# Tile 1's inverse deviation moved from GpSimd to ScalarE, and the sample-state pieces spread over more blocks of an MLP product

**Profile.** How to read it: one execution, slowest core, us unless ns; L and a number is a source line. 1 busy time by engine, 2 the same in 40 slices (tenths; PEclk the granted TensorE clock), 3 DMA queues, 4 the chain that set the end, 5 groups by cost and what they waited for, 6 DMA issues and landing times.

```text
span 2792.6 us, 67593 instructions; the slowest of 8 cores (2767.6 to 2792.6 us)
## 1 busy us (share of the span) xinstructions
PE 2307.9 (83%) x28766; PEld 1525.2 (55%) x28766; DVE 1389.9 (50%) x2469; ACT 1055.3 (38%) x2083; POOL 521.2 (19%) x481
## 2 busy tenths in 40 slices
PE   6959997666888895999776688989689978668899
PEld 4726653466265673565456625566456645663566
DVE  5844257455446454525655544646353474454521
ACT  3443144355331334424435533114442344553321
POOL 1140012211214103100231121410300033112100
PEclk9979998798699997999889869999889988886999
DMA  8678134800295561831680028646264067102721
GB/s 152 94 113 133 31 51 82 133 4 4 46 136 97 140 91 16 121 61 18 104 137 4 4 46 126 106 104 122 31 102 82 16 106 113 28 4 48 110 31 43
DMA packets 173383, 208.74 MB, mean 75 GB/s; under 512 B 12412, under 2 KB 138364, under 8 KB 172163
## 3 DMA queue, kind: packets, MB, share of 16 engines
q0 software_dynamic: 151312, 170.40, 40.9%
q1 hardware_dynamic: 21779, 34.01, 4.1%
HBM read 353.51 MB, written 16.61 MB: 133 GB/s over the span
## 4 chain that ended last, share of the span: by engine, by line
PE 66%; DVE 11%; issue 8%; DMA 6%; ACT 6%; POOL 3%; SPq 1%; DVEq 0%; ACTq 0%; POOLq 0%
PE pp L613 15%; PE pp L629 13%; PE pp L824 9%; PE pp L472 4%; PE pp L440 4%; POOL AR L2476 3%; DMA ring<-w_in 3%; PE pp L1084 2%; PE pp L731 2%; PE pp L768 2%; DMA AR<-swkv 2%; PE pp L753 1%; PE pp L1164 1%; PE pp L739 1%; PE pp L380 1%
## 5 line engine op out<-in xcount | busy, mean ns | idle before, releaser
L613 PE MATMUL pp<-AR,ring 128*128 128x320 bf16 (+2 forms) x3072 | 465.4, 315 | 20.1 <-DMA ring<-w_in 17.9
L629 PE MATMUL pp<-AR 128*128 128x384 bf16 (+2 forms) x3072 | 475.1, 314 | 0.0
L824 PE MATMUL pp<-AR 64*64 64x64 bf16 x13200 | 314.9, 205 | 163.1 <-issue 110.8
L613 PEld LDWEIGHTS pp<-AR,ring 128*128 128x128 bf16 x3072 | 303.1, 99 | 181.9 <-issue 30.0
L824 PEld LDWEIGHTS pp<-AR 64*64 64x64 bf16 x13200 | 290.7, 121 | 183.8 <-issue 181.7
L629 PEld LDWEIGHTS pp<-AR 128*128 128x128 bf16 x3072 | 302.4, 99 | 157.5
L1917 DVE TENSOR_TENSOR AR<-pp,AR 128x320 bf16<-128x320 f32 (+2 forms) x384 | 199.7, 521 | 267.5 <-ACT AR L1360 267.1
L1208 ACT ACTIVATE sq<-hT 128x384 bf16<-128x384 f32 (+2 forms) x240 | 109.8, 489 | 514.4 <-DVE hT L1923 416.0
L1360 ACT ACTIVATE AR<-pp 128x320 f32<-128x320 f32 (+2 forms) x384 | 177.4, 462 | 305.7 <-PE pp L613 275.4
L2164 DVE TENSOR_TENSOR AR<-pp,AR 128x512 bf16<-128x512 f32 x165 | 111.2, 689 | 178.5 <-PE pp L824 175.4
L1923 DVE TENSOR_TENSOR hT<-pp,hT 128x384 f32<-128x384 f32 (+2 forms) x96 | 49.9, 519 | 271.4 <-PE pp L629 271.1
(11 more groups left out here) (294 smaller groups left out, 3554.7 us busy)
## 6 DMA issues: line engine op xcount, KB each, us to landing
AR<-w_out POOLq DMA_DIRECT2D x48, 1024.0 KB, 18.6
ring<-w_in POOLq DMA_DIRECT2D x48, 1024.0 KB, 12.7
ring<-w_pw POOLq DMA_DIRECT2D x24, 512.0 KB, 10.7
ring<-w_k POOLq DMA_DIRECT2D x12, 1024.0 KB, 9.6
ring<-w_r POOLq DMA_DIRECT2D x12, 1024.0 KB, 10.8
ring<-w_v POOLq DMA_DIRECT2D x12, 1024.0 KB, 9.6
AR<-xp SPq DMA_DIRECT2D x15, 512.0 KB, 6.7
y_p<-AR SPq DMA_DIRECT2D x15, 512.0 KB, 12.5
```

Of the source, the lines that this page charges most:

```text
L613: m = e.matmul(ps[b][:, 0:n], wt[:, k, fi * 128:(fi + 1) * 128], hnb[:, k, c0:c0 + n], k == 0, k == 7)
L629: m = e.matmul(ps[b][:, 0:n], wo[:, f, o * 128:(o + 1) * 128], hid[t][:, f, 0:n], f == 0, f == 31)
L824: m = e.matmul(ps[bank][q, j * 64:(j + 1) * 64], l[q, j, :], r[q, j, :], pi == 0, pi == len(pairs) - 1)
```

**Old kernel.**

| | before |
| --- | --- |
| median of 3 runs | 2794.43 us (2782.72 to 2801.46) |
| the profiled execution's own time | 2794.28 us |
| its span on the slowest core | 2792.6 us (other cores from 2767.6) |
| TensorE busy | 2307.9 us, 83% of the span |
| VectorE busy | 1389.9 us, 50% |
| ScalarE busy | 1055.3 us, 38% |
| GpSimd busy | 521.2 us, 19% |
| GpSimd's L2476 (power -0.5, 128x160) | 3 of them, 78.0 us, mean 25,996 ns |
| L2476's share of the chain that ended last | 3% |
| L380, TensorE idle before it | 55.3 us, of it 52.5 us for ScalarE's L1208 |

**Task.**

```python
# layer 0: Conformer convolution, layer 1: RWKV-7; each followed by an MLP
c = depthwise_conv(glu(h @ w_pw1 + b_pw1)) + b_dw
mu = mean(c, -1); var = mean(square(c - mu), -1)            # over 1024 channels
cn = (c - mu) * rsqrt(var + LN_EPS) * ln_g + ln_b
h = h + silu(cn) @ w_pw2 + b_pw2
h = h + square(relu(rmsnorm(h) @ w_in)) @ w_out             # D_FF = 4096

def _wkv7_step(S, inp):                                     # one step for each sample
    sa = jnp.einsum('bhvk,bhk->bhv', S, -kk_t)
    S = S * w_t + sa[..., None] * (kk_t * a_t) + v_t[..., None] * k_t
    y = jnp.einsum('bhvk,bhk->bhv', S, r_t)
```

**Modification.** ScalarE makes tile 1's inverse deviation, as it already makes tile 0's, by logarithm and exponential, with a load of the table set that holds both ahead of them and a load of Silu's set after. VectorE's addition of LN_EPS and GpSimd's power go. VectorE makes tile 0's residual sums in pairs, two of them ahead of tile 1's first slice. The state pieces, until now one to each of the first eight blocks, start at blocks 0, 1, 3, 5, 6, 8, 10 and 11 of the product, and each ends one block later; the end of the samples' output moves from block 8 to block 12 and from block 10 to 14, and its ScalarE part from behind tile 0's sum of squares to block 12. The function that ScalarE now calls for tile 1 as well is

```diff
--- before.py
+++ after.py
@@ -181,7 +181,6 @@
     wD = sb("wD", [128, 8, 2, 32], BF16)
     aD = sb("aD", [128, 8, 2, 3], F32)
     blk1 = sb("blk1", [128, 128], BF16)
-    mhalf = sb("mhalf", [128, 1], F32)
     identf = sb("identf", [128, 128], F32)
     identb = sb("identb", [128, 128], BF16)
     onesb = sb("onesb", [128, 128], BF16)
@@ -1330,6 +1329,9 @@
                     evict(15)
                 if k == 3:
                     stats(1)
+            table(SET_LE)
+            rstd(1)
+            table(SET_SI)
             for k in range(9):
                 if k < 8:
                     silu(1, k)
@@ -1362,11 +1364,11 @@
                 for o in range(8):
                     w.wait_ge(*at("m2_res", g, l, t * 8 + o))
                     nrm_sq(q1 + 1, g, t, o, *T[t])
+                    if l == 1 and g == 1 and t == 1 and o == 4:
+                        sample_stat()
                     if l == 0 and t == 1:
                         h16(g, 0, o)
                 nrm_rs(q1 + 1, g, t, T[t][1])
-                if l == 1 and g == 1 and t == 0:
-                    sample_stat()
 
         def sample_stat():
             w.wait_ge(*at("ssd.ss_var"))
@@ -1676,7 +1678,6 @@
             w.on(e.memset(Sst[:], 0.0))
             w.on(e.memset(Sbf[:], 0.0)).then_inc(*sig("kd.k_S"))
             w.on(e.memset(gtail[:], 0.0))
-            w.on(e.memset(mhalf[:], -0.5))
             w.on(e.memset(blk1[:], 0.0)).then_inc(*sig("kd.k_b0"))
             w.on(e.memset(cD, 0.0)).then_inc(*sig("kd.k_cD"))
             w.wait_ge(*at("kd.k_b0"))
@@ -1831,7 +1832,7 @@
                     w.wait_ge(*at("c_si", g, 0, 6 + k))
                 h = n // 2
                 w.on(e.tensor_tensor(two_q(lt1[:, k % 2, 0:n]), two_q(cbuf[:, k, c0:c0 + n]), lmean[:, t, 0:h].unsqueeze(1).to_broadcast([128, 2, h]), ALU.subtract)).then_inc(*sig("cld.c_t0", g, t, k))
-                w.wait_ge(*at("cla.c_rstd" if t == 0 else "cp.c_rstd", g, t))
+                w.wait_ge(*at("cla.c_rstd", g, t))
                 w.wait_ge(*at("cld.c_t0", g, t, k))
                 w.on(e.tensor_tensor(two_q(lt1[:, k % 2, 0:n]), two_q(lt1[:, k % 2, 0:n]), lrstd[:, t, 0:h].unsqueeze(1).to_broadcast([128, 2, h]), ALU.mult)).then_inc(*sig("cld.c_t1", g, t, k))
 
@@ -1879,23 +1880,23 @@
                     csum(15)
                 if k == 5:
                     var(1)
-            w.wait_ge(*at("cld.c_var", g, 1))
-            w.on(e.tensor_scalar(lrstd[:, 1, 0:160], lrstd[:, 1, 0:160], LN_EPS, None, ALU.add)).then_inc(*sig("cld.c_veps", g))
+            res(0, 0)
+            res(0, 1)
             norm(1, 0)
             norm(1, 1)
-            for o in range(4):
-                res(0, o)
+            res(0, 2)
+            res(0, 3)
             norm(1, 2)
             norm(1, 3)
             h_ev(1, 1)
             res(0, 4)
+            res(0, 5)
             norm(1, 4)
-            res(0, 5)
+            res(0, 6)
+            res(0, 7)
             norm(1, 5)
             h_ev(1, 3)
-            res(0, 6)
             norm(1, 6)
-            res(0, 7)
             norm(1, 7)
             h_ev(1, 5)
             h_ev(1, 7)
@@ -1923,14 +1924,16 @@
                     w.on(e.tensor_tensor(hT[:, o, c0:c0 + n], ps[(64 + m_) % 6][:, 0:n], hT[:, o, c0:c0 + n], ALU.add)).then_inc(*sig("m2_res", g, l, m_))
                     if l == 0 and t == 1:
                         mix(g, 0, o)
-                    if l == 1 and g < 2 and m_ < 9:
-                        if m_ < 8:
-                            sample_a(8 * g + m_)
-                        if m_ >= 1:
-                            sample_b(8 * g + m_ - 1)
-                    if l == 1 and g == 1 and m_ == 8:
+                    if l == 1 and g < 2:
+                        for i in range(8):
+                            if m_ == (0, 1, 3, 5, 6, 8, 10, 11)[i] + 1:
+                                sample_b(8 * g + i)
+                        for i in range(8):
+                            if m_ == (0, 1, 3, 5, 6, 8, 10, 11)[i]:
+                                sample_a(8 * g + i)
+                    if l == 1 and g == 1 and m_ == 12:
                         sample_end()
-                    if l == 1 and g == 1 and m_ == 10:
+                    if l == 1 and g == 1 and m_ == 14:
                         sample_out()
             if l == 0:
                 hl(g, 0)
@@ -2472,8 +2475,6 @@
                 load_wo(g, 0, q)
             for i in range(6 if g == 0 else 3, 7):
                 load(g, i)
-            w.wait_ge(*at("cld.c_veps", g))
-            e.tensor_tensor(out=lrstd[:, 1, 0:160], in0=lrstd[:, 1, 0:160], in1=mhalf[:].to_broadcast([128, 160]), op=ALU.pow).then_inc(*sig("cp.c_rstd", g, 1))
             w.wait_ge(*at("c_si", g, 1, 7))
             w.wait_ge(*at("c_bk", g, 1, 7))
             load_wo(g, 0, 0)
```

**Estimate beforehand.** The prediction took TensorE to carry the kernel, idling behind GpSimd's power in the convolution and VectorE's state pieces in layer 1's MLP product: 2794 - 66 - 28 + 3 = 2703 us, range 2683 to 2732.

**Effect.** Change in run time: -3.5%.

The changed kernel took 2693.71 us (median of 4 runs, 2692.4 to 2697.96) beside 2791.76 us for the kernel before: a ratio of 0.9651 with a 95% interval of 0.9616 to 0.9686, or 98 us less. The page of the changed kernel is that of core 4, with a span of 2690.8 us; its lines are numbered one lower at TensorE's (L560 was L561, L379 was L380) and one higher at VectorE's (L1924 was L1923, L1848 was L1847).

What follows compares the result with a forecast made beforehand.

Steps and rivals of the forecast that it cites:

- both places: TensorE stands still in the convolution, behind GpSimd's 25.85 us power, and in layer 1's MLP product, where state pieces hold VectorE.
- 22 us for each group, 66 us in all: Convolution: removing GpSimd's power and its queueing, less some 2 us of Silu delay, gains 22 us a group, 66 us.
- The delay of Silu: Convolution, tile 1: the second table load on ScalarE delays Silu by some 2 us.
- where the forecast had about 2: Convolution: ScalarE's factor is ready about 2 us after tile 0's last merge, while VectorE does the first two sums.
- 14 us each, 28 us in all: Layer 1's MLP product: spreading the state pieces gains 14 us for each of two groups, 28 us in all.
- The reason given: Layer 1's MLP product: pieces hold VectorE; spreading gives their 6 us of VectorE work a block and a half.
- the first piece's wait for its load: Layer 1's MLP product, group 0: the first piece's 6.64 us wait for its load stays.
- group 0's loss of 19 us: Layer 1's MLP product: 87.7 us against about 69 us undisturbed loses about 19 us; the same taken for group 1.
- The 3 us that the forecast took back: Group 0: weight loads still run when the stall ends and the MLP comes 23 us sooner, costing 3 us.
- the forecast's strongest danger: Later pieces and output steps delay the next group's input, MLP waits for weights everywhere; some 95 us return, giving 2800 us.

**Why the prediction was right, and which of its sizes were off.**

The forecast was 2703 us, with 2683 to 2732 as its range; the time was 2693.71 us, where the kernel before took 2791.76 us. The mechanism was right at both places, and several sizes were off.

The main cause of the gain is that GpSimd's power of 26 us went from the path on which TensorE waited. Three times in a run VectorE's queue stood behind that power, with the residual sums that free TensorE's PSUM banks and the normalised slices that it needs next, and TensorE idled 75.4 us in all. With ScalarE's logarithm and exponential in its place TensorE idles 0.3 us there each time; the convolution's part of the change alone took 0.976 of the time of the kernel before (0.9737 to 0.9783, about 67 us). The rest, about 31 us, comes from the sample-state pieces, which VectorE now runs over more blocks of the MLP product (ratio 0.9888 with that part alone).

That it was the power, and not the order of VectorE's queue, is shown from both sides. With the residual sums moved ahead but the power kept, the ratio was 0.9957 (0.9938 to 0.9976), about 12 us: TensorE made one block more and then stood for 22.76 us, until the merge that needs the factor. With the power gone but the sums in their old place the ratio was 0.9677 (0.9649 to 0.9705), beside 0.9651 for the whole change (0.9616 to 0.9686); the stretches of the convolution were 6.2 us longer over the three groups than with the sums in pairs.

The forecast counted 22 us for each group, 66 us in all, from the power: the wait of some 24 us less some 2 us by which Silu comes later. That was too small. Two stretches of the span, up to the convolution's first residual sum and on to its last, give 71.9 us over the three groups (mean of the cores), 24 us each. On TensorE's side, as a mean of one group, the wait ahead of tile 0's fifth block fell by 24.55 us (24.87 to 0.32) and the one for Silu grew by 1.99 us; both are as the forecast had them. Three things stood in no term of it. The wait for residual sums ahead of tile 1's first block fell by 2.21 us (2.40 to 0.19); with the sums in their old place it was 2.40 us again, so this is what the sums in pairs give. Later waits, most of them for Silu, grew by 1.56 us. And TensorE's time outside the waits fell by 1.1 us (21.9 to 20.7), with the same matmuls. Its clock has a part in that: behind 24 us of idling the first block took 2.72 us, in 5 us with a granted clock of 0.50 (1.2 GHz throughout), and in the changed kernel it took 1.46 us at 1.00 (2.4 GHz). But the low clock did not vanish there. It came one block later, behind the wait for Silu, where two blocks took 2.42 and 1.96 us at 0.58 and 0.73, beside 2.32 and 1.47 us before, so that in this group the three blocks together gained 0.7 us and not 1.3.

The delay of Silu had the forecast size, but the second table load is only a part of it. In group 2 VectorE had tile 1's first slice ready at 1933.28 us, and the load ended at 1933.98: without the load Silu could have begun 0.7 us sooner. The rest of the 1.89 us is the chain of logarithm, exponential, VectorE's two steps and Silu itself; the inverse deviation came 2.7 us after the last merge of tile 0, where the forecast had about 2.

For the two products of layer 1's MLP the forecast counted 14 us each, 28 us in all. That was close: they fell from 87.5 to 75.1 us and from 94.5 to 80.7 us, 26.2 us together, and the product's part alone had the ratio 0.9888 (0.9864 to 0.9912). The reason given, that a piece's VectorE work was more than a block of TensorE's lasts, is borne out: with one piece to a block VectorE worked 6.35 us for each block (the second to the seventh of group 0, mean of the cores), where TensorE's block takes 4.70 us. It was tested against the loads' round trip. With one piece to a block but the order within it turned round, so that the loads came early enough, the products took 90.4 and 99.3 us. With the pieces spread and the old order within a block (a piece's start ahead of the last one's end) they took 72.9 and 79.9 us. What remains of the loss in group 0 is the first piece's wait for its load (7.8 us before, 8.1 us after, mean of the cores), as the forecast had it.

For group 1 the forecast took group 0's loss of 19 us as it stood. There the loss was 25 us (94.5 us beside some 69 us for sixteen undisturbed blocks, an estimate from 4.70 and 4.48 us a block). 12 us of it remain: 6.4 us are again the first piece's wait, and the last three blocks, among which the end of the samples' output now lies, take 18.6 us where undisturbed ones take 13.4. That the gain of 13.8 us still met the 14 us counted is in part luck.

What the forecast did not see is that the new order within a block costs something. VectorE reaches a piece's end right behind the residual sum, before GpSimd has finished, and waits 2 us; against the old order that is 1.7 and 1.1 us in the two products, from one run.

The 3 us that the forecast took back for weight loads in group 0 were 4.6 us: the stretch between the convolution and the first product grew from 85.7 to 90.3 us. Every core now waits there once for the MLP's weights, 1.8 to 5.8 us and 3.9 us in the mean, where the kernel before had one such wait, of 0.8 us, on one core. The other groups lost nothing there (84.7 and 85.2 us, beside 85.1 and 85.7). So the forecast's strongest danger, that weights or later pieces hold back every group, did not come: with the product's part alone the stretches behind the products stayed at 158.4 and 160.8 us, beside 158.5 and 160.5.

The terms that were off pull to both sides: 6 us too little for the power, 2 us too much for the products, 1.6 us too little taken back, and 2.6 us of gain in other stretches that no term had.

The two parts do not lean on each other, as far as the intervals tell: the convolution's part alone and the product's part alone had the ratios 0.976 and 0.9888, their product is 0.9651, and that is the ratio measured for both together.

The Trainium skill, "ScalarE: Activation LUTs", section "What ACT_TABLE_LOAD costs", puts a table switch at about 1283 ns for the load and 1380 ns for a drain, 2.66 us in all. The trace agrees with the load (1.28 us) and not with the drain: the exponential began at 1932.35 us and took 0.34 us, the load began at 1932.70 and Silu at 1934.00, so the switch took 1.3 us. By the page's figure the two switches would cost 5.3 us a group (an estimate), where the trace shows 2.6 us.

**What to carry to other kernels.**

An operation that looks small by its shape (128x160) can be the dearest in the kernel by its function: look at the mean of one instruction, and at who stands behind it in the next engine's queue. When a wait names an engine that only passes on a delay (TensorE waited for VectorE, which waited for GpSimd), remove the source; moving the waiter's own work forward gains one block until the next thing that needs the same result. Side work between the blocks of the busy engine should take no longer, on the engine that serves the blocks, than a block lasts (here 6.35 us beside 4.70 us was too much); where it hands over to another engine and back, the second half should not stand where the other engine is still at work.

**What the runs showed of the hardware.**

GpSimd's power with exponent -0.5 took 25.85 us for 160 float32 columns, 162 ns a column, while its multiplication of 512 float32 columns took 1.04 us, 2 ns a column. The Trainium skill, "GPSIMD Engine Reference", section "Elementwise — side-by-side cycle accounting", has about 2.6 cycles an element for a two-input addition; at 1.2 GHz that is 1.1 us for 512 columns (an estimate), and the trace's 1.04 us for the multiplication is near it. By that rate the power would have taken 0.35 us (an estimate); it took 75 times as long, so the rate is no guide to this function.

TensorE's granted clock was 0.50 in the 5 us behind the 24 us of idling, and eight matmuls of 384 columns took 2.72 us. In the changed kernel they took 1.46 us at 1.00, behind a wait of 0.32 us; behind the next wait, of 1.89 us, eight such matmuls took 2.42 us, in 2.5 us with a granted clock of 0.58. The length of that short wait does not settle it alone. Of the 24 groups on the eight cores, 5 made the same matmuls up to tile 1's first block in 7.2 us with a wait of 2.3 us for Silu, and 19 took 8.6 to 8.9 us with a wait of 1.9 to 2.1 us.

Overlap of VectorE and GpSimd made float32 operations on 512 columns longer. The addition that ends a piece took VectorE 1.53 us while GpSimd worked on the pieces and 0.68 us when GpSimd was idle (product of the kernel before); GpSimd's multiplication took 1.49 us in the mean beside VectorE and 1.04 us alone. The overlap does not always cost both: in the changed kernel VectorE's addition took 1.44 us where it overlapped that multiplication, which kept its 1.04 us. With the order of the change GpSimd's three operations of a piece took 3.67 us instead of 4.34 (mean of the cores), 10.7 us over the sixteen pieces, which is the rest of the 89 us that GpSimd lost.
